# Odd layer's projections as Strassen blocks, with operand sums on GpSimd

## What was changed

Each odd head's four column blocks are handled as two pairs, and the 2,080 tokens as 4 times two blocks of 260. A pair of column blocks by a pair of token blocks, with the features in two halves of 512, is one 2 x 2 block product. It is made from 7 half products of 4 matmuls (128 x 128 weights, 260 tokens) in place of 8. GpSimd makes the sums of weights and of tokens that the 7 products need; the differences of tokens that every head uses are made once, in place in `xT`, in the first head. ScalarE copies the first product and one corner out of PSUM, and VectorE adds the others up. `rstd`, no longer needed in the odd layer, holds the token sums.

So that the products need no factor for each token, the even layer's output projection now scales the stream in place, by gain and inverse root, and writes the unscaled stream to memory beforehand; after the last product it is read back into `xT`. GpSimd no longer scales the odd weights. The order of the sums, logarithms, silus and transposes beside the projection is changed to go by groups.

```diff
@@ new functions
+GW = 260
+NG = NT // (2 * GW)
+STEPS = 7
+FIRST, LEFT, RIGHT = (2, 1, 3)
+MIDDLE = 0
+def halves(n):
+    a = 2 * GW * n
+    return slice(a, a + GW), slice(a + GW, a + 2 * GW)
+def groups_until(token):
+    return -(-token // (2 * GW))
+def product(pe, k, s, w, mix, cols, u, pair, n, i):
+    g = 2 * NG * u + NG * pair + n
+    f1, f2 = [slice(c * P, (c + 1) * P) for c in cols]
+    t1, t2 = halves(n)
+    low, high = slice(0, 4), slice(4, 8)
+    if i == 0:
+        if pair == n == 0:
+            pe.wait_ge(s["w_mixed"], 8 * u + 1)
+        if g:
+            pe.wait_ge(s["first_kept"], 2 * g)
+        bank, a, b = FIRST, w[:, low, f1], k.xT[:, low, t1]
+    elif i == 1:
+        pe.wait_ge(s["w_mixed"], 4 * (2 * u + pair) + 2)
+        if u == 0:
+            pe.wait_ge(s["x_mixed"], NG if pair else n + 1)
+        if g:
+            pe.wait_ge(s["taken"], 5 * g - 1)
+        bank, a, b = LEFT, w[:, low, f2], k.xT[:, low, t2]
+    elif i == 2:
+        pe.wait_ge(s["w_mixed"], 4 * (2 * u + pair) + 3)
+        pe.wait_ge(s["t_mixed"], 3 * g + 1)
+        bank, a, b = MIDDLE, mix.s2, mix.ta
+    elif i == 3:
+        pe.wait_ge(s["t_mixed"], 3 * g + 2)
+        if g:
+            pe.wait_ge(s["taken"], 5 * g)
+        bank, a, b = RIGHT, mix.s1, mix.tb
+    elif i == 4:
+        pe.wait_ge(s["first_kept"], 2 * g + 1)
+        bank, a, b = FIRST, w[:, high, f1], k.xT[:, high, t1]
+    elif i == 5:
+        pe.wait_ge(s["t_mixed"], 3 * g + 3)
+        pe.wait_ge(s["taken"], 5 * g + 2)
+        bank, a, b = LEFT, w[:, high, f2], mix.ta
+    else:
+        pe.wait_ge(s["w_mixed"], 4 * (2 * u + pair) + 4)
+        pe.wait_ge(s["taken"], 5 * g + 3)
+        bank, a, b = RIGHT, mix.s4, k.xT[:, high, t2]
+    for j in range(4):
+        last = pe.matmul(k.ps[bank][:, 0:GW], a[:, j, :], b[:, j, :], start=(j == 0 and i < 4), stop=(j == 3), skip_group_check=(i > 3))
+    last.then_inc(s["made"], 1)
+def mix_group(pool, k, s, w, mix, cols, u, pair, n, loaded):
+    g, q = 2 * NG * u + NG * pair + n, 2 * u + pair
+    f1, f2 = [slice(c * P, (c + 1) * P) for c in cols]
+    t1, t2 = halves(n)
+    low, high = slice(0, 4), slice(4, 8)
+    if n == 0:
+        if pair == 0:
+            pool.wait_ge(*loaded)
+        if g:
+            pool.wait_ge(s["made"], STEPS * (g - 1) + 4)
+        pool.tensor_tensor(mix.s1, w[:, low, f2], w[:, high, f2], ALU.add).then_inc(s["w_mixed"], 1)
+        pool.wait_ge(s["w_mixed"], 4 * q + 1)
+        pool.tensor_tensor(w[:, low, f2], w[:, low, f1], w[:, low, f2], ALU.subtract).then_inc(s["w_mixed"], 1)
+        pool.tensor_tensor(mix.s2, mix.s1, w[:, low, f1], ALU.subtract).then_inc(s["w_mixed"], 1)
+    if q == 0:
+        pool.tensor_tensor(k.xT[:, low, t2], k.xT[:, high, t2], k.xT[:, low, t2], ALU.subtract).then_inc(s["x_mixed"], 1)
+        pool.wait_ge(s["x_mixed"], n + 1)
+    if g:
+        pool.wait_ge(s["made"], STEPS * (g - 1) + 6)
+    pool.tensor_tensor(mix.ta, k.xT[:, low, t2], k.xT[:, low, t1], ALU.add).then_inc(s["t_mixed"], 1)
+    pool.wait_ge(s["t_mixed"], 3 * g + 1)
+    pool.tensor_tensor(mix.tb, k.xT[:, high, t2], mix.ta, ALU.subtract).then_inc(s["t_mixed"], 1)
+    if n == 0:
+        if g:
+            pool.wait_ge(s["made"], STEPS * g)
+        pool.wait_ge(s["w_mixed"], 4 * q + 3)
+        pool.tensor_tensor(mix.s4, w[:, high, f1], mix.s2, ALU.subtract).then_inc(s["w_mixed"], 1)
+    pool.wait_ge(s["made"], STEPS * g + 3)
+    pool.wait_ge(s["t_mixed"], 3 * g + 2)
+    pool.tensor_tensor(mix.ta, k.xT[:, high, t1], mix.ta, ALU.subtract).then_inc(s["t_mixed"], 1)
+def keep_first(act, k, s, mix, g):
+    act.wait_ge(s["made"], STEPS * g + 1)
+    if g:
+        act.wait_ge(s["taken"], 5 * g - 2)
+    act.copy(mix.p, k.ps[FIRST][:, 0:GW]).then_inc(s["first_kept"], 1)
+def keep_corner(act, k, s, g, out):
+    act.wait_ge(s["made"], STEPS * g + 5)
+    act.copy(out, k.ps[FIRST][:, 0:GW]).then_inc(s["first_kept"], 1)
+def take_middle(dve, k, s, mix, g):
+    dve.wait_ge(s["made"], STEPS * g + 3)
+    dve.wait_ge(s["first_kept"], 2 * g + 1)
+    if g:
+        dve.wait_ge(s["taken"], 5 * g)
+    dve.tensor_tensor(mix.v, mix.p, k.ps[MIDDLE][:, 0:GW], ALU.add).then_inc(s["taken"], 1)
+    dve.wait_ge(s["taken"], 5 * g + 1)
+    dve.tensor_tensor(mix.p, mix.v, k.ps[LEFT][:, 0:GW], ALU.add).then_inc(s["taken"], 1)
+def take_far_corner(dve, k, s, mix, g, out):
+    dve.wait_ge(s["made"], STEPS * g + 4)
+    dve.wait_ge(s["taken"], 5 * g + 2)
+    dve.tensor_tensor(out, mix.p, k.ps[RIGHT][:, 0:GW], ALU.add).then_inc(s["taken"], 1)
+def take_left(dve, k, s, mix, g, out):
+    dve.wait_ge(s["made"], STEPS * g + 6)
+    dve.tensor_tensor(out, mix.v, k.ps[LEFT][:, 0:GW], ALU.add).then_inc(s["taken"], 1)
+def take_right(dve, k, s, mix, g, out):
+    dve.wait_ge(s["made"], STEPS * g + 7)
+    dve.tensor_tensor(out, mix.v, k.ps[RIGHT][:, 0:GW], ALU.add).then_inc(s["taken"], 1)
+class Mixed:
+    def __init__(self, left, tokens, held):
+        self.s1, self.s2, self.s4 = [left[:, i] for i in range(3)]
+        self.ta, self.tb = [tokens[:, 4 * GW * i:4 * GW * (i + 1)].rearrange("p (j n) -> p j n", j=4) for i in range(2)]
+        self.p, self.v = held[:, 0, :], held[:, 1, :]
@@ output_projection
-        load_weights, scale_weights = head_weights(k, io, "C", 0, w_loaded, w_scaled)
+            load_weights(sp, k, io, ("C", 0), w_loaded)
+            for n in range(NC - 1):
+                sp.wait_ge(y_added, KT * (n + 1))
+                sp.dma_start(k.x_kept[:, :, chunk(n)], k.xT[:, :, chunk(n)]).then_inc(spilled[n], 16)
+            for m in range(KT):
+                sp.wait_ge(y_added, KT * (NC - 1) + m + 1)
+                sp.dma_start(k.x_kept[:, m, chunk(NC - 1)], k.xT[:, m, chunk(NC - 1)]).then_inc(spilled[NC - 1], 16)
+            sp.wait_ge(w_loaded, 64)
...
+            def scale(n):
+                dve.wait_ge(rooted, n + 1)
+                dve.wait_ge(spilled[n], 16 if n < NC - 1 else 16 * KT)
+                for m in range(KT):
+                    x = k.xT[:, m, chunk(n)]
+                    dve.scalar_tensor_tensor(x, x, k.g_odd[:, m:m + 1], total[:, n, :], ALU.mult, ALU.mult).then_inc(scaled, 1)
...
+                    if n and m == 5:
+                        scale(n - 1)
+            add_square(NC * KT - 1)
+            scale(NC - 1)
...
+                act.wait_ge(logged, n + 1)
+                act.activation(total[:, n, :], total[:, n, :], ACT.Exp, scale=-0.5).then_inc(rooted, 1)
...
-                act.activation(k.rstd, total.rearrange("p n c -> p (n c)"), ACT.Exp, scale=-0.5).then_inc(logged, 1)
@@ odd_heads
+        mix = Mixed(sbuf("wmix", [P, 3, 4, P]), k.rstd, sbuf("held", [P, 2, GW]))
...
-        ORDER = (0, 1, 3, 2)
-        PBANK = (1, 7)
+        COLS = ((0, 1), (3, 2))
+        LAST = 2 * NG
+        group = lambda u, g: LAST * u + g
+        all_made = lambda u: STEPS * LAST * (u + 1)
...
         def _(pool):
-            for u in range(1, len(HEADS)):
-                pool.wait_ge(s["w_loaded"], 64 * u)
-                pool.tensor_tensor(k.w[:, :, :], k.w[:, :, :], repeat(k.g_odd, 2, 4 * P), ALU.mult).then_inc(s["w_scaled"], 1)
+            pool.wait_ge(s["f_ready"], 1)
+            for u in range(len(HEADS)):
+                for pair in range(2):
+                    for n in range(NG):
+                        mix_group(pool, k, s, k.w, mix, COLS[pair], u, pair, n, (s["w_loaded"], 64 * u) if u else (s["f_ready"], 1))
+            pool.wait_ge(s["made"], all_made(len(HEADS) - 1))
+            for m in range(KT):
+                pool.dma_start(k.xT[:, m, :], k.x_kept[:, m, :]).then_inc(s["x_back"], 16)
...
+            def sum_features(u, m, c):
+                at = NC * m + c
+                if at == 0 and u == 0:
+                    pe.wait_ge(s["cols_ready"], 1)
+                pe.wait_ge(s["sq_done"], 2 * u + m + 1)
+                if at >= 4:
+                    pe.wait_ge(s["ln_done"], 2 * NC * u + at - 3)
+                pe.matmul(k.ps[4 + at % 4][:, 0:CH], k.c("ones"), squares[m][:, c * CH:(c + 1) * CH], start=True, stop=True).then_inc(s["ss_done"], 1)
...
-                for at in range(PROJ):
-                    project(u, at)
-                    if u == 0 and at == NC - 1:
-                        forget_columns()
-                    if at in (NC + 1, 2 * NC + 1):
-                        m = at // NC - 1
-                        if u == 0 and m == 0:
-                            pe.wait_ge(s["cols_ready"], 1)
-                        pe.wait_ge(s["sq_done"], 2 * u + m + 1)
-                        if m:
-                            pe.wait_ge(s["ln_done"], 2 * NC * u + NC)
-                        feature_sums(pe, k, squares[m]).then_inc(s["ss_done"], 1)
-                    if at > 3 * NC:
-                        turn_kv(u, at - 3 * NC - 1)
-                    if at == PROJ - 2:
-                        scores(u, 0, 0)
+                if u:
+                    pe.wait_ge(s["scores_kept"], before(u))
```

(173 more changed lines are left out.)

41 lines of the change are left out of this document (10 added, 31 removed).

## The program it belongs to

```python
def rms_norm(x, g):
    xf = x.astype(F32)
    y = xf * lax.rsqrt(jnp.mean(xf * xf, -1, keepdims=True) + EPS)
    return y.astype(x.dtype) * g

def odd_layer(x, norm_g, w_in, w_out, cq_g, ck_g, f_b, dq_g, dk_g, past):
    h = rms_norm(x, norm_g)
    cq, ck, cv, cg, cf, dq, dk, dv, dg = split_cols(h @ w_in, ODD_SPLITS)
    scale = HEAD_DIM ** -0.5
    cq = rms_norm(heads(cq, H_C), cq_g) * scale
    ck = rms_norm(heads(ck, H_C), ck_g)
    cv = heads(cv, H_C)
    logf = jax.nn.log_sigmoid((cf + f_b).astype(F32))
    dq = rms_norm(heads(dq, H_D), dq_g) * scale
    dk = rms_norm(heads(dk, H_D), dk_g)
    dv = heads(dv, H_D)
    ...
    o = jnp.concatenate([o_c.reshape(b, L, W_C) * jax.nn.silu(cg), o_d.reshape(b, L, W_D) * jax.nn.silu(dg)], -1)
    y = o @ w_out
    return x + y.astype(x.dtype), ck, cv, logf, kbuf_new, vbuf_new
```

## The kernel as it stood

| What | Value |
|---|---|
| Time, median of 3 runs | 4393.02 us (4389.53 to 4397.18) |
| Profiled execution: its span | 4393.6 us |
| PE (matmuls) busy | 4036.3 us, 92% |
| PEld (weight loads) busy | 2503.2 us, 57% |
| DVE busy | 1686.7 us, 38% |
| ACT busy | 934.9 us, 21% |
| POOL busy | 153.1 us, 3% |
| Odd heads' projections, first to last | 2020.6 to 3607.3 us |

### Profiler output for the unedited kernel

How to read it: one execution, slowest core, us unless ns; L and a number is a source line. 1 busy time by engine, 2 the same in 40 slices (tenths; PEclk the granted TensorE clock), 3 DMA queues, 4 the chain that set the end, 5 groups by cost and what they waited for, 6 DMA issues and landing times. The chain is left out here.

```text
span 4393.6 us, 58263 instructions
## 1 busy us (share of the span) xinstructions
PE 4036.3 (92%) x23591; PEld 2503.2 (57%) x23591; DVE 1686.7 (38%) x3827; ACT 934.9 (21%) x1549; POOL 153.1 (3%) x80
## 2 busy tenths in 40 slices
PE   7989989898899998899999999999999998889897
PEld 4575856657455555454566666656565655344443
DVE  3564736556222222112424242515141425444442
ACT  3332323233010111012222222222222222000111
POOL 1000000000000000000000000000000000000000
PEclk8999999999899999999999999999999998999898
DMA  4010020101615613300101010101020203889887
GB/s 119 6 31 14 6 44 6 45 6 21 194 17 177 193 57 127 110 30 11 39 20 39 20 39 20 39 22 46 15 61 1 61 20 119 276 285 311 289 296 232
DMA packets 248392, 380.29 MB, mean 87 GB/s; under 512 B 20425, under 2 KB 151374, under 8 KB 245434
## 3 DMA queue, kind: packets, MB, share of 16 engines
q1 hardware_dynamic: 189598, 187.89, 15.1%
q10 hardware_dynamic: 48528, 152.06, 10.1%
q0 software_dynamic: 10000, 36.61, 2.4%
HBM read 328.93 MB, written 114.56 MB: 101 GB/s over the span
## 5 line engine op out<-in xcount | busy, mean ns | idle before, releaser
L1617 PE MATMUL ps<-xT,big 128*128 128x416 f32 x2560 | 902.2, 513 | 0.0
L1617 PEld LDWEIGHTS ps<-xT,big 128*128 128x128 f32 x2560 | 484.7, 190 | 398.0 <-issue 397.4
L469 PE MATMUL ps<-xT,big 128*128 128x416 f32 x1280 | 456.5, 518 | 11.1 <-POOL big L460 6.9
L1773 DVE TENSOR_TENSOR big<-ps,rstd 128x416 f32<-128x416 f32 x160 | 94.7, 592 | 800.0 <-PE ps L1617 800.0
L469 PEld LDWEIGHTS ps<-xT,big 128*128 128x128 f32 x1280 | 245.4, 193 | 218.7 <-issue 210.5
L2186 PE MATMUL ps<-o_words,big 128*128 128x512 f32 x512 | 286.6, 648 | 22.9 <-DVE xT L2340 14.0
L1694 PE MATMUL ps<-vtok,wt 128*128 128x128 f32 x1696 | 237.1, 280 | 24.0 <-DVE wt L1847 23.4
L1415 PE MATMUL ps<-big,wout 128*128 128x416 f32 x640 | 227.2, 517 | 18.4 <-DMA big<-scr_o 18.4
L1161 PE MATMUL ps<-xT,big 128*128 128x416 f32 x640 | 230.7, 521 | 9.2 <-PEq L152 9.2
L2283 DVE STREAM_TRANSPOSE big<-rstd 128x512 f32<-128x512 f32 x312 | 208.1, 692 | 73.8 <-DMA rstd<-in_cache_fox_k 55.6
L1161 PE MATMUL ps<-xT,w_other 128*128 128x416 f32 x640 | 230.9, 518 | 0.1
(11 more groups left out here) (447 smaller groups left out, 5175.1 us busy)
## 6 DMA issues: line engine op xcount, KB each, us to landing
rstd<-in_cache_fox_k SPq DMA_DIRECT2D x256, 256.0 KB, 4.3
vring<-in_cache_fox_v ACTq DMA_DIRECT2D x240, 256.0 KB, 4.7
out_win_k_sample<-in_cache_win_k ACTq DMA_DIRECT2D x8, 4088.0 KB, 33.6
out_win_v_sample<-in_cache_win_v ACTq DMA_DIRECT2D x8, 4088.0 KB, 45.6
big<-in_w_in_odd SPq DMA_DIRECT2D x32, 512.0 KB, 6.9
o_words<-scr_o POOLq DMA_DIRECT2D x8, 2048.0 KB, 11.4
rstd<-in_cache_win_k SPq DMA_DIRECT2D x56, 256.0 KB, 5.7
vring<-in_cache_win_v ACTq DMA_DIRECT2D x52, 256.0 KB, 5.1
```

The lines of the kernel that those rows point to most:

```text
L469: last = pe.matmul(k.ps[banks[at % 2]][:, 0:CH], k.w[:, j, m * P:(m + 1) * P], k.xT[:, j, n * CH:(n + 1) * CH], start=(j == 0), stop=(j == ...
L1617: last = pe.matmul(k.ps[PBANK[at % 2]][:, 0:CH], k.w[:, j, m * P:(m + 1) * P], k.xT[:, j, n * CH:(n + 1) * CH], start=(j == 0), stop=(j == ...
```

## Timing with the edit

Faster: a run takes 2.7% less time than it did.

The changed kernel takes 4272.64 us (median, 4269.52 to 4273.68) against 4395.1 us for the kernel before on the same chip: ratio 0.9728, 95% interval 0.9716 to 0.974, or 122.5 us less. The prediction was 4408 us. The profiled execution spans 4267.7 us.

The account below looks back on a forecast made before the run. TensorE was taken to bound the odd layer, with GpSimd's ring of sums exceeding a group of products. The terms -57 + 40 + 18 + 10 + 4 = +15 us gave 4408 us, range 4358 to 4470.

Parts of the forecast that it names:

- TensorE's share: Odd layer's projection matmuls: a head falls from 56.4 to 49.3 us, so eight heads save 57 us at most.
- GpSimd's ring: Odd projection: three token sums, a weight sum and hand-offs take 7.0 us a group against 6.2; 40 us lost in all.
- The slower rival: Odd projection's sums on GpSimd: two full operands cost 1.3 times the row's price, 7 us more a head, kernel 4464 us.
- The additions: Odd heads: the excess per group plus some 2.6 us of weight sums at a column-pair change give back about 5 us a head.
- ScalarE and the normalization: Odd heads: TensorE waits for corner copies queued on ScalarE and additions behind the normalization, perhaps 2 us a head, 18 in all.
- The first head and the stage boundary: First odd head: token differences and first sums, some 10 us; scaling the last chunk ahead of the odd layer, some 4 us.
- The side that the prediction named as the strongest against it: Odd projection: transposes, feature sums and pair change already fill the ring's slack, TensorE stays the bound, kernel about 4365 us.

## Afterwards

### Why the prediction was wrong

**The main cause.** The kernel became 122.5 us faster, and some 110 us of this come from TensorE, which bounds the odd layer: it does seven products where it did eight, and GpSimd's sums fit beside them. With the eighth product put back, and all else of the change kept, the kernel took 4382.84 us, 110.2 us more. With the scaled stream alone and no blocks it took 4396.18 us, as before. Starts in the trace agree: 448 records of 219 ns a head for 320 of 349 ns, 13.6 us in each of eight heads.

**The step that failed: TensorE's share was taken at half its size.** The prediction set a head at 160 matmuls of 352 ns, 56.4 us, and the most that could be saved at 57 us. But 902.2 us in 2560 records is 112.8 us a head: the code has 1280 matmuls, and each leaves two records. The saving is twice the term, 109 us by steps. The profile's row could have told it: 902.2 us divided by 8 heads needs no count at all. The same slip halved a group of products, from 12.3 to 6.2 us, and so made GpSimd and ScalarE look too slow for it. With 109 us saved and nothing for these two, the prediction's sum gives 4393 - 109 + 10 + 4 = 4298 us. The kernel took 25 us less still: the transposes' waits for evictions went (2.8 us a head) and 12 us arose ahead of the odd layer, while attention grew by 9.7 us. The Trainium skill (FP8 and Floating Point Precision, TensorE Precision Notes) gives true fp32 four passes through the array. The trace fits: two records of 349 ns over 416 columns are 1.68 ns a column, four cycles at 2.4 GHz.

**GpSimd's ring, +40 us predicted, cost almost nothing.** The prediction held the ring, three token sums and the product that frees their buffer, to be longer than a group of products. The price of a sum was too low and the conclusion still wrong. A token sum took 2.39 us where 1.78 us was scaled from a multiplication with a broadcast operand, so the ring of three sums and a product of 1.75 us is some 9 us without its hand-offs, not 7.0. But a group of products is 56 records of 219 ns, 12.3 us, not 6.2. With half a token sum more, 1.29 us, TensorE waited only 0.4 us for GpSimd in the third head; with two sums more, 4.8 us, it waited 16.5 us. The slower rival named in the prediction, sums of two full operands at 1.3 times the price, was right about the sums (2.3 ns an element against 1.71) and wrong about the loss, for which its ring of 8.5 us would have had to pass 12.3. The additions were short too: 0.8 us in seven groups and 2.6 us at the pair change are some 8 us a head, not 5, and 1.5 us in seven groups are 10.5 us, not 7. The Trainium skill (GPSIMD Engine Reference, section 3.1) gives 4497 ns for 2048 elements, by my estimate 2.2 ns each. The trace is near it: 2391 ns for 1040 are 2.3.

**ScalarE and the normalization, +18 us predicted, cost nothing.** The prediction had TensorE wait for the copies and sums queued behind them. Their durations were nearly as read (logarithm 607 ns, table load 1283, normalization 2534 for 2374), but a group lasts 12.3 us, not 6.2, and no wait of TensorE for them shows in a head.

**The first head and the stage boundary, +10 and +4 us, were about right.** In the first head TensorE waited 6.2 us for GpSimd's first sums. From its first matmul to the next head's it gained 7.6 us (215.3 to 207.7), where the second head, of the same branch, gained 15.0; of that head's loss 1.8 us lie in its attention, at a granted clock of 0.98, which the prediction did not have. At the boundary the pause between the output projection and the forget rows grew by 3.3 us: forget rows of the kernel before, then of the kernel after, with TensorE's idle time in front; the last output matmuls had begun at 1999.9 and 1983.3 us.

```profile
2010.62 9.56 PE L1593 MATMUL ps<-xT,fw 128*4 128x512 f32 x64 [7.33 <-DVE fw L1746]
```

```profile
1997.34 8.93 PE L1733 MATMUL ps<-xT,fw 128*4 128x512 f32 x64 [10.68 <-DMA fw<-in_w_in_odd]
```

**The side that the prediction named as the strongest against it was the right one**: TensorE stays the bound and the sums fit beside it. Its 4365 us carried the halved saving too.

**What stays open.** In the profiled executions 12.4 us of 125.9 arose ahead of the odd layer, in the first layer's unchanged code. Three kernels with the same first layer, and a product or token sums added to the odd one, did not have them (2017.2 to 2022.5 us at the first odd product, against 2008.2 and 2020.6 before). The odd heads' 114.6 us is the better size of the change. Open too is why the granted clock fell to 0.96 to 0.98 in the attention of three of the first four heads, which by an estimate (what is missing to 1.00, in three stretches of 92 to 94 us) cost some 7 of the 9.7 us by which attention grew.

### What to carry to other kernels

Take a stage's time from its busy total divided by the times it runs, and check the count of records against the loops of the code before giving one matmul a price. When work moves to a slower engine, compare its whole ring with the whole step of the engine that bounds the stage, at that engine's true length. A block scheme with 7 products for 8 pays where the matmul's time goes by its columns and the sums hide; here the ring had some 2.4 us of room in 12.3, by an estimate (4.8 us added to it brought 16.5 us of waits to a head, in seven groups 2.4 each).

### What the runs showed of the hardware

Two full operands cost GpSimd 2.3 ns an element (2391 ns for 1040), where a broadcast operand cost 1.71 (7017 ns for 4096). And GpSimd and VectorE slow one another: GpSimd's second sum, 2.39 us as a rule, took 4.36 us where VectorE's normalization, with two operands in SBUF, ran beside it. This befell all 16 of the 64 sums that met a normalization, each for 2.1 us, so GpSimd all but stood still meanwhile. The view of the sum's line in the kernel after, and its timeline, one engine after the other:

```profile
L554 POOL TENSOR_TENSOR rstd<-xT,rstd x64: 2383/2396/4365, 2015.6 to 3466.9; 128x1040 f32<-128x1040 f32 x64
```

```profile
2478.11 2.41 POOL L552 TENSOR_TENSOR rstd<-xT 128x1040 f32<-128x1040 f32 x1 [4.27 <-PE ps L527]
2480.60 4.36 POOL L554 TENSOR_TENSOR rstd<-xT,rstd 128x1040 f32<-128x1040 f32 x1
```

```profile
2480.16 2.54 DVE L1910 SCALAR_TENSOR_TENSOR big<-big,qgain,sc 128x2080 f32<-128x2080 f32 x1
```

The normalization itself went from 2.37 to 2.54 us. The Trainium skill (GPSIMD Engine Reference, section 8) tells of such contention with VectorE's instructions that have two inputs in SBUF; the trace agrees. Short waits of TensorE had a second price. With two token sums more a group, and some 16.5 us of waits a head, the granted clock of the second to eighth heads read 0.96 in place of 1.00, and TensorE was busy 64 us longer in them with the same work; with half a sum more and 0.4 us of waits, the third head's projection stayed at 1.00.
